# First transfers in a new order, first weights in halves, matmuls on ones at the start, and early small stages at later windows

## The chip, the cores and the metric

The kernel runs on one core of a Trainium2 chip. The metric is the device time of one execution in microseconds (us). A difference of less than about 0.2% (5 us here) cannot be told from no change with this kernel.

## What is computed

Two transformer blocks over 256 tokens of width 2048, in float32. The part that the change touches is the start of the first block: the product of the memory tokens with `w_mem_kv`, and the first of the products of the tokens with `w_in`.

```python
xn = rms_norm(h, attn_norm_g)
proj = xn @ w_in
(gq, gk, gv, gg, ga, fq, fk, fv, fg, ff, mq, mg) = jnp.split(proj, _split_points(), axis=-1)
log_a = jax.nn.log_sigmoid((ga @ gla_a_w2 + gla_a_b)) / GLA_TAU
mn = rms_norm(mem, mem_norm_g)
mk, mv = jnp.split(mn @ w_mem_kv, 2, axis=-1)
mk = rms_norm(mk.reshape(B, mem.shape[1], MEM_HEADS, HEAD_DIM), mem_k_norm_g)
```

After it come three kinds of attention, an output product, a feed-forward block (`w_up`, `w_down`), and the second block with a bidirectional recurrence and a convolutional feed-forward. All of these are the same before and after the change.

## The kernel before

All large products run as a sequence of **windows**. A window is 128 x 1024 floats of weights (512 KB), and there are 856. Each weight tile and each activation is split into a high and a low part: ScalarE (ACT) copies `raw` into `w_high` (L1034), VectorE (DVE) subtracts to get `w_low` (L1325), and TensorE (PE) makes three products of them, high x high, high x low and low x high. A window of the kind "tokens" has 12 matmuls, at L754, L755 and L756. The activations of the memory tokens (`in_mem_t`) and of the tokens (`in_x_t`) are split in the same way, two chunks of 128 features at a time, by the stage `act_split`: ACT at L1047, DVE at L1356. There are eight such stages for each.

A plan, written out by hand in `plan_inputs`, says what each engine does around each window. `put_early(w, ...)` and `put(w, ...)` place a stage at window w, before or after the split of the weights of window w + 5. `walk` gives this order to every engine, and every engine runs its own part of it strictly in that order, with semaphores between them. So a stage that waits holds up everything behind it on its engine. The split of window s on ACT waits until window s - 5 is done; the load of window w on the queue of SyncE (SP) waits until the low part of window w - 6 is made, since `raw` has six slots.

The stages that matter here, all once:

- `constants`: small conversions on ACT (L1299 to L1307) and DVE, from loads that wait at `const_loaded`.
- `stat_in` for `mem` and for `x`: two squares of 128 x 2048 with a sum on ACT (L1067), a small DVE step (L1333), and a power on GpSimd (POOL, L686) that gives `rstd`. For `x` it needs the load of H (`h_loaded`).
- `copy_job` (`mv`, ACT L1092), and `head_square` and `head_norm` of `mk`: ACT L1121, then on DVE a reduction (L1408), a small step (L1333), a wait for POOL (L696), two small steps (L1412) and two products (L1418).
- `split_small`: high and low part of the narrow weights `w_small`, ACT L1133 and DVE L1424. Then `small_product` on PE, 48 matmuls at L818.
- `diagonal_rstd` (DVE L1379) and, some windows on, `rows` on PE (one matmul, L809), which needs `diag_made` of it.
- `head_turn` of `mk` (eight transposes, L800), `small_evict` (DVE), and `decay_product` (four matmuls on PE, L828), then the logarithms and a cumulative sum.

Windows 0 to 7 make `mv`, 8 to 15 make `mk`, and from 16 on eight windows each make `fq`, `fk` and so on.

Of the kernel before, what the change touches and what calls it, by code (L numbers as in the profile page):

```python
# [6 lines left out]
F32 = mybir.dt.float32  # L7
# [14 lines left out]
AHEAD = 5  # L22
DFF = 4 * D
# [169 lines left out]
def plan_inputs(p):  # L193
# [6 lines left out]
    p.put(4, "constants")  # L200
    p.put(8, "stat_in", "mem")
    p.put_early(12, "copy_job", mv.buf, "mv", "mem")
# [3 lines left out]
    p.put(16, "stat_in", "x")  # L206
    p.put(18, "small_product")
    p.put(19, "head_turn", "mkT", "mk_g")
    p.put(19, "diagonal_rstd", "x")
    p.put(21, "rows")  # L210
    p.put(22, "small_evict")
    p.put(23, "decay_product")
    p.put(24, "log_sigmoid", "decay")
    p.put(25, "finish_decay")
    p.put(26, "log_sigmoid", "fox")
    p.put(27, "fox_cumsum")
    for name, col in (("fq", FQ), ("fk", FK), ("fv", FV), ("fg", FG), ("mq", MQ), ("mg", MG), ("gq", GQ),
# [7 lines left out]
        if name in ("fq", "fk", "mq"):  # L225
            p.put_early(j.end, "head_square", j.buf, "x")
            p.put(j.end, "head_norm", j.buf, "x")
            p.put(j.end + 4, "head_turn", {"fq": "qTf", "fk": "kTf", "mq": "qTm"}[name], name + "_g")
# [253 lines left out]
def build(nc, d, out):  # L482
    ctx = ExitStack()
    with ctx:
# [3 lines left out]
        def sem(name):  # L488
            return ctx.enter_context(nc.semaphore(name))
# [91 lines left out]
        in_loaded = {n: [sem(f"{n}_loaded{i}") for i in range(4)] for n in ("mem", "x")}  # L581
# [34 lines left out]

        block = ctx.enter_context(nc.Block())

        @block.sync
        def _(sp):  # L620
            cut = VEC["out_g"][0]
            first = [lambda i=i: sp.dma_start(in_t["mem"][:, 4 * i:4 * i + 4, :],
                                              d["mem_t"][:, 4 * i:4 * i + 4, :]).then_inc(in_loaded["mem"][i], 16)
                     for i in range(4)]
# [10 lines left out]
            sp.dma_start(ident[:, :], d["ident"]).then_inc(const_loaded, 16)  # L635
            sp.dma_start(vec[:, cut:VECS], d["vecs"][:, cut:VECS]).then_inc(const_loaded, 16)
            load(4)
            load(5)
            sp.dma_start(sibling_raw, d["sibling"]).then_inc(const_loaded, 16)
            sp.dma_start(causal_raw, d["causal"]).then_inc(const_loaded, 16)  # L640
# [1185 lines left out]
```

## Time and profile before

| | before |
|---|---|
| median of 3 runs | 2538.05 us (2536.02 to 2539.41) |
| profiled execution, device time | 2539.18 us |
| span of the profiled execution, first to last instruction | 2537.4 us |
| PE busy | 2509.7 us, 99% of the span |
| DVE busy | 1667.2 us, 66% |
| ACT busy | 1232.5 us, 49% |

The profile gives the busy time of each engine, the waits, and every instruction with its start and length from the beginning of the span. The granted clock is that of TensorE: 1.00 is 2.4 GHz, 0.50 is 1.2 GHz. Matmuls overlap in the records (a record of 0.39 us every 0.227 us), so the distance between starts is what one costs. The same holds for ACT and DVE: a split of 1.06 us on ACT is followed by the next instruction after 0.95 us.

### The profile page before, as it was taken

The page shows a single profiled execution, that of the slowest core. Times are in us where ns is not written, and L with a number is a line of the kernel's source. Part 1 is how long each engine was busy: PE and PEld are TensorE (multiplying, and loading weights), DVE is VectorE, ACT ScalarE, POOL GpSimd, SP SyncE. Part 2 cuts the span into 40 slices and gives each one's busy share as a digit, 9 for nine tenths or more (in the row PEclk, how much of TensorE's full clock was granted, in tenths as well). Part 3 has the DMA queues.
Part 4 walks back from the last instruction along what each step waited for, and adds up shares of the span by engine and source line. Part 5 has one row for each costly group of instructions (what it writes and reads, how often), then busy time and mean ns, then how long its engine had stood idle before and what let it go on. Part 6 is the DMA issues. An engine that isn't in the chain of part 4 may idle for free.

```text
span 2537.4 us, 35187 instructions
## 1 busy us (share of the span) xinstructions
PE 2509.7 (99%) x14534; PEld 2137.7 (84%) x14534; DVE 1667.2 (66%) x1813; ACT 1232.5 (49%) x1466; POOL 28.6 (1%) x26
## 2 busy tenths in 40 slices
PE   8999999999999999999999999999999999999998
PEld 6878888888888888888888888888888888888886
DVE  6645766555565555555677777775776777777777
ACT  7645344444443443445545454544555444444443
POOL 0100000000000000000000000000000000000000
PEclk9999999999999999999999999999999999999999
DMA  9445445555556555555555455555465555555553
GB/s 379 155 137 166 158 157 175 183 191 192 191 190 192 190 191 193 189 191 183 179 163 170 163 170 163 169 181 184 160 206 189 192 188 190 194 191 186 188 189 127
DMA packets 127488, 465.79 MB, mean 184 GB/s; under 512 B 14272, under 2 KB 14528, under 8 KB 126432
## 3 DMA queue, kind: packets, MB, share of 16 engines
q1 hardware_dynamic: 127328, 463.54, 55.6%
q8 instruction: 115, 1.88, 0.3%
q14 instruction: 45, 0.37, 0.0%
HBM read 461.38 MB, written 2.10 MB: 183 GB/s over the span
## 4 chain that ended last, share of the span: by engine, by line
PE 92%; issue 3%; DMA 2%; DVE 2%; ACT 1%; DVEq 0%; SPq 0%; POOL 0%; ACTq 0%; POOLq 0%
PE job L765 30%; PE job L772 15%; PE job L754 14%; PE job L756 14%; PE job L755 14%; DMA raw<-in_weights 1%; DMA M<-in_x_t 1%; PE att L957 1%; PE att L900 1%; PE att L788 0%; DVE w_low L1325 0%; PE att L800 0%; PE att L977 0%; PE att L868 0%; PE att L995 0%
## 5 line engine op out<-in xcount | busy, mean ns | idle before, releaser
L1325 DVE TENSOR_TENSOR w_low<-raw,w_high 128x1024 fp32r<-128x1024 f32 x856 | 1041.9, 1223 | 705.9 <-ACT w_high L1034 704.1
L1034 ACT ACTIVATE w_high<-raw 128x1024 fp32r<-128x1024 f32 x856 | 902.8, 1057 | 887.4 <-PE job L756 487.1
L765 PE MATMUL job<-actA,w_high 128*128 128x512 f32 x3328 | 835.7, 393 | 0.1
L765 PEld LDWEIGHTS job<-actA,w_high 128*128 128x128 f32 x3328 | 599.4, 189 | 108.3 <-issue 0.3
L772 PEld LDWEIGHTS job<-actA,w_low 128*128 128x128 f32 x3328 | 454.0, 190 | 32.6
L754 PE MATMUL job<-w_high,actB 128*128 128x512 f32 x1184 | 463.0, 391 | 10.3 <-DVE w_low L1325 9.9
L772 PE MATMUL job<-actA,w_low 128*128 128x256 f32 x3328 | 464.0, 282 | 0.0
L755 PE MATMUL job<-w_low,actB 128*128 128x512 f32 x1184 | 461.6, 390 | 0.0
L756 PE MATMUL job<-w_high,actB 128*128 128x512 f32 x1184 | 461.4, 390 | 0.0
L754 PEld LDWEIGHTS job<-w_high,actB 128*128 128x128 f32 x1184 | 222.9, 188 | 57.1 <-DVE w_low L1325 10.5
L756 PEld LDWEIGHTS job<-w_high,actB 128*128 128x128 f32 x1184 | 222.7, 188 | 46.4
L755 PEld LDWEIGHTS job<-w_low,actB 128*128 128x128 f32 x1184 | 222.8, 188 | 45.3
L754 PE MATMUL job<-w_high,actA 128*128 128x512 f32 x576 | 231.3, 402 | 0.0
L756 PE MATMUL job<-w_high,actA 128*128 128x512 f32 x576 | 225.4, 391 | 0.0
L755 PE MATMUL job<-w_low,actA 128*128 128x512 f32 x576 | 225.2, 391 | 0.0
L1225 ACT ACTIVATE slots<-job 128x512 f32<-128x512 f32 x102 | 60.7, 596 | 146.0 <-PE job L772 146.0
L756 PEld LDWEIGHTS job<-w_high,actA 128*128 128x128 f32 x576 | 108.5, 188 | 23.4
L754 PEld LDWEIGHTS job<-w_high,actA 128*128 128x128 f32 x576 | 108.6, 189 | 22.9 <-issue 0.3
L755 PEld LDWEIGHTS job<-w_low,actA 128*128 128x128 f32 x576 | 108.6, 189 | 20.9
L1512 DVE TENSOR_TENSOR slots<-job,slots 128x512 f32<-128x512 f32 x102 | 70.4, 690 | 81.2 <-ACT slots L1225 81.0
L1201 ACT ACTIVATE M<-slots 128x1024 f32<-128x1024 f32 x28 | 32.3, 1153 | 69.3 <-DVE slots L1552 69.3
L1276 ACT ACTIVATE slots<-slots,vec 128x256 f32<-128x256 f32 x88 | 37.6, 498 | 25.1 <-DVE slots L1520 25.1
(206 smaller groups left out, 1174.4 us busy)
## 6 DMA issues: line engine op xcount, KB each, us to landing
raw<-in_weights SPq DMA_DIRECT2D x856, 512.0 KB, 3.4
M<-in_mem_t SPq DMA_DIRECT2D x4, 512.0 KB, 7.5
slots<-in_mem SPq DMA_DIRECT2D x2, 1024.0 KB, 14.6
M<-in_x_t SPq DMA_DIRECT2D x4, 512.0 KB, 14.0
H<-in_x SPq DMA_DIRECT2D x1, 2048.0 KB, 15.1
out<-H SPq DMA_DIRECT2D x8, 256.0 KB, 3.2
slots<-in_w_small SPq DMA_DIRECT2D x1, 1024.0 KB, 13.9
slots<-in_post_mix_g SPq DMA_DIRECT2D x1, 1024.0 KB, 4.7
```

What stands on the lines that cost most here:

```text
L754: nc.tensor.matmul(to, ah, w_high[:, slot, cols], start=begins and cc == 0, stop=False)
L755: nc.tensor.matmul(to, ah, w_low[:, slot, cols], start=False, stop=False)
L756: mm = nc.tensor.matmul(to, al, w_high[:, slot, cols], start=False, stop=ends and cc == job.per - 1)
L765: nc.tensor.matmul(J[job.buf][:, x, :], w_high[:, slot, cols], act_both[job.act][:, c, :, :].rearrange("p a t -> p (a t)"), start=begins a ...
L772: mm = nc.tensor.matmul(J[job.buf][:, x, T:2 * T], w_low[:, slot, cols], act_high[job.act][:, c, :], start=False, stop=ends and cc == job. ...
L900: mm = nc.tensor.matmul(att[:, head % 2, at:at + 64], gla_head(gla["KS"], head, tok), hview(gla_head(gla["QP"], head, tok), m)[:, :, 1, :] ...
L1034: nc.scalar.activation(w_high[:, s % AHEAD, :], raw[:, s % RAW_SLOTS, :], ACT.Copy)\
L1201: nc.scalar.activation(to, crossed(2, 0, 1024, m), ACT.Copy).then_inc(S["keys_set"], 1)
L1225: nc.scalar.activation(by_feature(JOIN[to][:, half_ * COLS:(half_ + 1) * COLS]), J[buf][:, :, T:2 * T], ACT.Copy).then_inc(S["low_copied"], 1)
L1276: ins = nc.scalar.activation(to[:, x * T:(x + 1) * T], z_conv[:, x * T:(x + 1) * T], ACT.Copy, scale=conv_w(which, b, x, 1))
L1325: nc.vector.tensor_tensor(w_low[:, s % AHEAD, :], raw[:, s % RAW_SLOTS, :], w_high[:, s % AHEAD, :].bitcast(F32), ALU.subtract).then_inc(l ...
L1512: nc.vector.tensor_tensor(x, J[buf][:, :, 0:T], x, ALU.add).then_inc(S["joined"], 1)
```

## The change

Nothing is computed differently. The change has five parts.

1. **Loads on SP.** The memory activations come in eight pieces of 256 KB instead of four of 512 KB, one ahead of each of the windows 0 to 7. The gains (`vec`, 16 KB) are loaded from ACT's queue. The rows of `mem` come after the weights of windows 8 and 10 instead of 6 and 7, the four pieces of `in_x_t` after 11 to 14 instead of 12 to 15, the constants after 15 instead of among the first four windows, `w_small` after 17 instead of 9, and H in two halves after 19 and 20 instead of whole after 17.
2. **First weights in halves.** Window 0 is loaded, split and waited for in two halves of 512 columns (`first_loaded`, `first_high`, `first_low`).
3. **PE on ones.** Before window 0, PE makes 12 matmuls 128 x 128 of `ones` with itself into a bank that nobody reads.
4. **The splits of `x`** stand at windows 9 to 16 instead of 7 to 14.
5. **Small stages later.** `constants` 4 to 14, `stat_in mem` 8 to 9, `copy_job mv` 12 to 13, `split_small` 15 to 19, `stat_in x` 16 to 20, `diagonal_rstd` 19 to 21, `rows` 21 to 22, `head_turn mk` 19 to 22, `small_product` 18 to 23, `small_evict` 22 to 24, `decay_product` 23 to 26, and what follows by 3. `head_norm` of `mk` stays at 15. The `head_turn` of `fq`, `fk` and `mq` come one window later.

```diff
@@ plan_inputs
     for i in range(KC // 2):
         p.put_early(i - AHEAD, "act_split", "mem", i)
-        p.put_early(7 + i, "act_split", "x", i)
+        p.put_early(9 + i, "act_split", "x", i)
-    p.put(15, "split_small")
     p.put(15, "head_norm", mk.buf, "mem")
-    p.put(18, "small_product")
-    p.put(19, "diagonal_rstd", "x")
-    p.put(21, "rows")
+    p.put(19, "split_small")
+    p.put(20, "stat_in", "x")
+    p.put(21, "diagonal_rstd", "x")
+    p.put(22, "rows")
+    p.put(22, "head_turn", "mkT", "mk_g")
+    p.put(23, "small_product")
@@ sync
-            sp.dma_start(vec[:, 0:cut], d["vecs"][:, 0:cut]).then_inc(gains_loaded, 16)
-            for w in range(4):
-                first[w]()
-                load(w)
+            memory(0)
+            sp.dma_start(raw[:, 0, 0:COLS], d["weights"][0][:, 0:COLS]).then_inc(first_loaded, 16)
+            sp.dma_start(raw[:, 0, COLS:2 * COLS], d["weights"][0][:, COLS:2 * COLS]).then_inc(raw_loaded[0], 16)
+            for w in range(1, 6):
+                memory(w)
                 load(w)
@@ tensor
                 if job.kind == "tokens":
-                    pe.wait_ge(low_ready, w + 1)
+                    if w > 0:
+                        pe.wait_ge(low_ready, w + 1)
                     for cc, c in enumerate(chunks):
+                        if w == 0:
+                            pe.wait_ge(*((first_low, 1) if cc == 0 else (low_ready, 1)))
@@
+            pe.wait_ge(ones_set, 1)
+            for _ in range(WARM):
+                nc.tensor.matmul(att[:, 3, 0:P], ones[:, :], ones[:, :], start=True, stop=True)
@@ scalar
+            act.dma_start(vec[:, 0:cut], d["vecs"][:, 0:cut]).then_inc(gains_loaded, 16)
@@ scalar, split of window 0 (vector likewise, into first_low and low_ready)
+                if s == 0:
+                    act.wait_ge(first_loaded, 16)
+                    nc.scalar.activation(w_high[:, 0, 0:COLS], raw[:, 0, 0:COLS], ACT.Copy).then_inc(first_high, 1)
+                    act.wait_ge(raw_loaded[0], 16)
+                    nc.scalar.activation(w_high[:, 0, COLS:2 * COLS], raw[:, 0, COLS:2 * COLS], ACT.Copy)\
+                        .then_inc(high_ready, 1)
+                    return
```

On DVE, before, between the split of window 20 and the diagonal. The `L1325` with x2 makes the low parts of windows 19 and 20, L1424 is `split_small`, L1408 to L1418 is `head_norm` of `mk`, the L1325 behind it is window 21, and the L1333 with `in_sums_x` is `stat_in x`:

```order
L1356 SCALAR_TENSOR_TENSOR actA<-M,vec,actA 128x256 x2
L1325 TENSOR_TENSOR w_low<-raw,w_high 128x1024 x2
L1424 TENSOR_TENSOR actB<-slots,actB 128x8x256
L1408 TENSOR_REDUCE sums<-slots 128x8
L1333 TENSOR_SCALAR msq<-sums 128x8
L1412 TENSOR_SCALAR sums<-rstd,rstd_mem 128x4 x2
L1418 TENSOR_TENSOR slots<-job,sums 128x512 x2
L1325 TENSOR_TENSOR w_low<-raw,w_high 128x1024
L1333 TENSOR_SCALAR msq<-in_sums_x 128x2
```

The same place in the changed kernel (L1357 is the low part of a window, here 20, then 21 to 24, 25 and 26; L1388 is the last `act_split` of `x`, L1456 is `split_small`, L1411 the diagonal):

```order
L1357 TENSOR_TENSOR w_low<-raw,w_high 128x1024
L1440 TENSOR_REDUCE sums<-slots 128x8
L1365 TENSOR_SCALAR msq<-sums 128x8
L1444 TENSOR_SCALAR sums<-rstd,rstd_mem 128x4 x2
L1450 TENSOR_TENSOR slots<-job,sums 128x512 x2
L1388 SCALAR_TENSOR_TENSOR actA<-M,vec,actA 128x256 x2
L1357 TENSOR_TENSOR w_low<-raw,w_high 128x1024 x4
L1456 TENSOR_TENSOR actB<-slots,actB 128x8x256
L1357 TENSOR_TENSOR w_low<-raw,w_high 128x1024
L1365 TENSOR_SCALAR msq<-in_sums_x 128x2
L1357 TENSOR_TENSOR w_low<-raw,w_high 128x1024
L1411 TENSOR_SCALAR diag<-ident,rstd_x 128x128 x2
```

The last split of `x` now stands behind `head_norm`, and `split_small` four windows further on, close ahead of the diagonal.

On PE, before, the end of window 18, then `small_product`, then the start of window 19:

```order
L754 MATMUL job0<-w_high,actA 128x512
L755 MATMUL job0<-w_low,actA 128x512
L756 MATMUL job0<-w_high,actA 128x512
L818 MATMUL att<-actA,actB 128x256 x48
L754 MATMUL job0<-w_high,actA 128x512
```

On PE in the changed kernel, the end of window 22, then `rows` and `head_turn` of `mk`, then the start of window 23, behind which `small_product` (L831) follows:

```order
L767 MATMUL job0<-w_high,actA 128x512
L768 MATMUL job0<-w_low,actA 128x512
L769 MATMUL job0<-w_high,actA 128x512
L822 MATMUL att<-diag,ones 128x256
L813 MATMUL att<-ident,slots 128x128 x8
L767 MATMUL job0<-w_high,actA 128x512
```

So `small_product` no longer stands ahead of windows 19 to 23, but behind them, and `rows` is now ahead of it.

## Rows read from the trace of the kernel before

**Rows 1.** The page: busy time of the engines, share of the span, instructions.

```profile
PE 2509.7 (99%) x14534; PEld 2137.7 (84%) x14534; DVE 1667.2 (66%) x1813; ACT 1232.5 (49%) x1466; POOL 28.6 (1%) x26
```

**Rows 2.** Timeline of the start: start us, us, engine, line, what [idle before <-releaser].

```profile
1.18 0.42 SPq L622 DMA_DIRECT2D M<-in_mem_t  x1
...
6.18 0.91 ACT L1047 ACTIVATE actB<-M,vec 128x256 fp32r<-128x256 f32 x2 [3.96 <-DMA M<-in_mem_t]
...
9.93 0.79 PE L754 MATMUL job<-w_high,actB 128*128 128x512 f32 x1 [9.93 <-DVE w_low L1325]
...
10.12 1.06 ACT L1034 ACTIVATE w_high<-raw 128x1024 fp32r<-128x1024 f32 x1 [0.70 <-DMA raw<-in_weights]
...
14.67 0.40 PE L754 MATMUL job<-w_high,actB 128*128 128x512 f32 x1
```

**Rows 3.** Timeline of ACT, 31 to 60 us.

```profile
31.57 0.29 ACT L1299 ACTIVATE ident<-ident 128x128 bf16<-128x128 f32 x1
...
34.51 0.23 ACT L1307 ACTIVATE lb<-lb 128x32 f32<-128x32 f32 x1
...
39.74 0.91 ACT L1047 ACTIVATE actA<-M,vec 128x256 fp32r<-128x256 f32 x2 [1.49 <-DMA M<-in_x_t]
...
43.26 1.90 ACT L1067 ACTIVATE slots<-slots 128x2048 f32<-128x2048 f32 x1
...
47.19 0.90 ACT L1047 ACTIVATE actA<-M,vec 128x256 fp32r<-128x256 f32 x2
47.99 1.05 ACT L1034 ACTIVATE w_high<-raw 128x1024 fp32r<-128x1024 f32 x1
48.94 0.89 ACT L1047 ACTIVATE actA<-M,vec 128x256 fp32r<-128x256 f32 x2
...
58.99 1.24 ACT L1121 ACTIVATE slots<-job,rstd_mem 128x512 f32<-128x512 f32 x2
```

**Rows 4.** Timeline of DVE, 63 to 77 us.

```profile
63.02 2.29 DVE L1424 TENSOR_TENSOR actB<-slots,actB 128x2048 fp32r<-128x2048 f32 x1 [0.58 <-ACT actB L1133]
65.22 1.21 DVE L1408 TENSOR_REDUCE sums<-slots 128x8 f32<-128x1024 f32 x1
...
68.40 0.36 DVE L1412 TENSOR_SCALAR sums<-rstd,rstd_mem 128x4 f32<-128x4 f32 x2 [1.76 <-POOL rstd L696]
68.80 1.29 DVE L1418 TENSOR_TENSOR slots<-job,sums 128x512 f32<-128x512 f32 x2
70.00 1.22 DVE L1325 TENSOR_TENSOR w_low<-raw,w_high 128x1024 fp32r<-128x1024 f32 x1
71.14 0.16 DVE L1333 TENSOR_SCALAR msq<-in_sums_x 128x2 f32<-128x2 f32 x1
...
76.45 0.48 DVE L1379 TENSOR_SCALAR diag<-ident,rstd_x 128x128 f32<-128x128 f32 x2
```

**Rows 5.** Timeline of POOL, and of PE around its small stages.

```profile
71.38 1.60 POOL L686 TENSOR_TENSOR rstd_x<-msq,half 128x2 f32<-128x2 f32 x1 [3.01 <-DVE msq L1333]
...
65.36 6.01 PE L818 MATMUL att<-actA,actB 128*128 128x256 f32 x48 [1.11 <-DVE actB L1424]
...
86.86 1.96 PE L828 MATMUL att<-slots 32*128 32x256 f32 x8 [0.52 <-issue]
...
100.70 0.39 PE L754 MATMUL job<-w_high,actA 128*128 128x512 f32 x1
...
101.38 1.03 PE L800 MATMUL att<-ident,slots 128*128 128x128 f32 x8
...
1789.61 3.26 PE L788 MATMUL att<-ident,H 128*128 128x128 f32 x16 [3.78 <-DVE H L1655]
```

**Rows 6.** Stretches: us, busy time by engine, granted clock, DMA share, GB/s.

```profile
35.00:40.00 5.00, 5.00 (x24) 4.14 (x23) 3.22 (x8) 2.38 (x3) 0.00 (x0) 1.00 1.03 410
88.00:92.00 4.00, 4.00 (x12) 2.97 (x11) 3.38 (x6) 0.59 (x1) 0.00 (x0) 0.64 0.48 176
1790.00:1792.00 2.00, 2.00 (x12) 2.00 (x11) 2.00 (x6) 1.25 (x4) 0.00 (x0) 0.50 0.00 0
```

More of the change, by code:

```diff
@@ L198, in plan_inputs @@
         p.put_early(i - AHEAD, "act_split", "mem", i)
-        p.put_early(7 + i, "act_split", "x", i)
-    p.put(4, "constants")
-    p.put(8, "stat_in", "mem")
-    p.put_early(12, "copy_job", mv.buf, "mv", "mem")
+        p.put_early(9 + i, "act_split", "x", i)
+    p.put(14, "constants")
+    p.put(9, "stat_in", "mem")
+    p.put_early(13, "copy_job", mv.buf, "mv", "mem")
     p.put_early(15, "head_square", mk.buf, "mem")
-    p.put(15, "split_small")
     p.put(15, "head_norm", mk.buf, "mem")
-    p.put(16, "stat_in", "x")
-    p.put(18, "small_product")
-    p.put(19, "head_turn", "mkT", "mk_g")
-    p.put(19, "diagonal_rstd", "x")
-    p.put(21, "rows")
[L211 to L216, printed above, removed]
+    p.put(19, "split_small")
[4 more added lines that the diff above has]
+    p.put(23, "small_product")
+    p.put(24, "small_evict")
+    p.put(26, "decay_product")
+    p.put(27, "log_sigmoid", "decay")
+    p.put(28, "finish_decay")
+    p.put(29, "log_sigmoid", "fox")
+    p.put(30, "fox_cumsum")
     for name, col in (("fq", FQ), ("fk", FK), ("fv", FV), ("fg", FG), ("mq", MQ), ("mg", MG), ("gq", GQ),
@@ L227, in plan_inputs @@
             p.put(j.end, "head_norm", j.buf, "x")
-            p.put(j.end + 4, "head_turn", {"fq": "qTf", "fk": "kTf", "mq": "qTm"}[name], name + "_g")
+            p.put(j.end + 5, "head_turn", {"fq": "qTf", "fk": "kTf", "mq": "qTm"}[name], name + "_g")
         elif name in ("fv", "gv0", "gv1"):
@@ L580, in build @@
         high_ready, low_ready, window_done = sem("high_ready"), sem("low_ready"), sem("window_done")
-        in_loaded = {n: [sem(f"{n}_loaded{i}") for i in range(4)] for n in ("mem", "x")}
+        in_loaded = {n: [sem(f"{n}_loaded{i}") for i in range(k)] for n, k in (("mem", 8), ("x", 4))}
+        first_loaded, first_high, first_low = sem("first_loaded"), sem("first_high"), sem("first_low")
         mem_rows_loaded = sem("mem_rows_loaded")
@@ L620, in _, with memory @@
         def _(sp):
[L621 to L624, printed above, removed]
+            def memory(i):
+                sp.dma_start(in_t["mem"][:, 2 * i:2 * i + 2, :],
+                             d["mem_t"][:, 2 * i:2 * i + 2, :]).then_inc(in_loaded["mem"][i], 16)
             def load(w):
@@ L629, in load @@
                 sp.dma_start(raw[:, w % RAW_SLOTS, :], d["weights"][w]).then_inc(raw_loaded[w % RAW_SLOTS], 16)
-            sp.dma_start(vec[:, 0:cut], d["vecs"][:, 0:cut]).then_inc(gains_loaded, 16)
-            for w in range(4):
-                first[w]()
-                load(w)
[L635 to L640, printed above, removed]
+            memory(0)
[3 more added lines that the diff above has]
+                memory(w)
+                load(w)
             for w in range(6, PLAN.windows):
+                if w < 8:
+                    memory(w)
                 load(w)
-                if w in (6, 7):
-                    rows = slice((w - 6) * P, (w - 5) * P)
-                    sp.dma_start(in_rows["mem"][w - 6], d["mem"][rows, :]).then_inc(mem_rows_loaded, 16)
-                elif w in (12, 13, 14, 15):
-                    i = w - 12
+                if w in (8, 10):
+                    i = (w - 8) // 2
+                    sp.dma_start(in_rows["mem"][i], d["mem"][i * P:(i + 1) * P, :]).then_inc(mem_rows_loaded, 16)
+                elif w in (11, 12, 13, 14):
+                    i = w - 11
                     sp.wait_ge(S["low_made"], KC // 2)
@@ L1323, in split @@
             def split(w, s):
+                if s == 0:
+                    for half_, made, signal in ((slice(0, COLS), first_high, first_low),
+                                                (slice(COLS, 2 * COLS), high_ready, low_ready)):
+                        dve.wait_ge(made, 1)
+                        nc.vector.tensor_tensor(w_low[:, 0, half_], raw[:, 0, half_],
+                                                w_high[:, 0, half_].bitcast(F32), ALU.subtract).then_inc(signal, 1)
+                    return
                 dve.wait_ge(high_ready, s + 1)
```

20 lines of the change are left out of this document (14 added, 6 removed).

## The prediction

> **What bounds the kernel now.** I read the page first, then the waits of PE, then the timelines of ACT and DVE in the first 105 us, since only this stretch changes. PE is busy for 2509.7 of 2537.4 us [rows 1], so nothing in the loads or splits can bring more than what PE loses in the touched stretch. It loses there: 9.93 us until the first matmul, and 2.0 us more right behind it: window 0 begins at 9.93 and window 1 only at 14.67, while 12 matmuls at full speed take 12 x 0.227 = 2.72 us (three starts lie between 100.70 and 101.38) [rows 2, 5]. Then 1.11 us ahead of `small_product`, 0.52 us ahead of `decay_product` [rows 5], and a granted clock of 0.64 in the 4 us behind it, 4 x 0.36 = 1.4 us of full speed, about 1.7 us with its end just after 92 us [rows 6]. The reader is to see two more things. First, the DMA engines are full in the stretch from 35 to 40 us as in those around it (share 1.03 at 410 GB/s [rows 6]), so a load comes when the bytes ahead of it are through. Second, ACT and DVE run without a pause from the first piece of `in_x_t` at 39.74 us on [rows 3, 4]: they do not follow PE there, they lead it by little.
>
> **The front.** The first memory piece is issued one issue (0.42 us) earlier and holds 0.26 MB less, 0.65 us at 0.41 MB/us [rows 2, 6]: ACT begins at 6.18 - 0.42 - 0.65 = 5.1 us. ACT 0.91 us, then DVE's part (as long), then half a low part (0.65 us, half of 1.22 and a little): PE starts at about 7.5 us instead of 9.93. The bounds are 6.9 us (the first piece lands with less delay, since the queue is empty) and 8.3 us (small pieces bring nothing). The weights of window 1 come behind 1.57 MB instead of 2.11 MB: ACT begins on them at 10.12 - 0.42 - 1.3 = 8.4 us, and their low part is made 2.3 us later, at 10.7 us [rows 2, 4]. If the 12 matmuls on ones have raised the clock, window 0 is done by 10.2 us and window 1 starts at 10.7; if not, it starts at up to 7.5 + 12 x 0.43 = 12.7 us. Before it was 14.67. So PE gains 2.0 to 4.0 us here, and 4.0 is what I take. Their own cost is nothing: they stand in a time in which PE has no operands. If the clock stays low all the same, the next part shows that this is covered up to 2 us.
>
> **The middle: a new wait at window 21.** What comes later is set by ACT and DVE, and I add up their work from a load. The weights of window 14 have 13.6 MB up to their end (memory 2.1, 15 windows 7.9, rows of `mem` 2.1, three pieces of `in_x_t` 1.6). Before, the first piece of `in_x_t` had 13.6 MB too, constants and `w_small` included, and ACT began on it at 39.74 [rows 3]; 0.42 us earlier is 39.3. From there ACT has no gap up to the split of window 20: six splits of windows 14 to 19 at 0.95 (47.99 to 48.94), six of `x` at 0.80 (47.19 to 47.99), two squares of `mem` 3.93 (43.26 to 47.19), `copy_job` and `head_square` 1.14 each (two activations of 128 x 512, as in the row at 58.99), constants 3.1 (31.57 to 34.74) [rows 3]: 5.7 + 4.8 + 3.9 + 2.3 + 3.1 = 19.8. The split of window 20 starts at 59.1 and DVE's part of it at 60.2. Now DVE: 1.14 (70.00 to 71.14), the reduction and the small step 1.42, the wait for POOL 1.8, `L1412` and `L1418` 1.6, the last split of `x` 0.8, the low part of window 21 1.23 [rows 4]: 8.0 us, so 68.2 us. PE can be at window 21 at 10.7 + 20 x 2.72 = 65.1 us. It waits there for about 3.1 us. Before, `small_product` (6.01 us on PE [rows 5]) stood at window 18 and gave DVE this time; in the changed kernel nothing stands there. That is also why the clock of the first windows hardly counts: up to 3.1 us lost ahead of window 21 are lost in this wait. With DMA at 0.42 MB/us the wait is about 1 us shorter, with a gap in the transfers 1 us longer; I keep 1 and 4 us as ends.
>
> **The middle: a new wait at `rows`.** From the end of the low part of window 21, DVE makes those of windows 22, 23, 24 (3.4), `split_small` 2.2, window 25 (1.14), the small step of `stat_in x` 0.2, then waits for POOL (1.7, [rows 5]), with window 26 inside that time, and the diagonal 0.48 [rows 4]: 9.1 us, so 77.3 us. `rows` stands on PE behind window 22, which ends at 68.2 + 5.4 = 73.6. PE waits for 3.7 us. Queued behind it are `head_turn`, windows 23 on and `small_product`; all of it shifts. Its start does not depend on PE at all as long as PE comes by 77.3, and this makes it the term that sets the sum. It could be lower by 1 us if DVE's gaps close, or higher by 1.
>
> **The sum.** From 77.3: `rows` 0.43, `head_turn` 0.9, window 23 2.72, `small_product` 6.0, windows 24 and 25 5.4, `decay_product` 1.7 to 2.0: window 26 starts at 94.6. The waits ahead of `small_product` and `decay_product` are gone, since their operands have been ready for a window or more. Before, window 26 started 24 matmuls ahead of the transposes at 101.38, at 95.9 us [rows 5]. So of 4.0 us at the start, 1.1 and 0.5 us of waits and 1.7 us of clock, together 7.3 us, only 1.3 us are left. Against this stands the clock behind the new wait. After the wait of 3.78 us at 1789.61 the granted clock was 0.50 in 1790 to 1792, and 16 transposes took 3.26 us where 8 take 1.03 [rows 5, 6], 1.2 us more; nearest to my 3.7 us is this row, not the one of 1.11 us. I take 1.3 us, with 0 and 2.5 as ends. The sum is 0.0 us: 2539.18 us for an execution like the profiled one, whose span is 2537.4. Its time is 1.1 us above the median of three, which is within their spread, so I forecast the median of 2538.05, rounded to **2538.1 us**, between 2536.0 and 2540.2 for this case. The rest (H in two halves at 19 and 20, constants at 15, the later `head_turn`) I cost at nothing: the bytes up to H are 20.4 MB, through at about 56 us, and the squares need it at 67 us; the cover would be gone if transfers were 10 us late.
>
> **A rule of the skill.** The trace shows 410 GB/s with pieces of 512 KB and more queued one behind the other [rows 6]. The Trainium skill, DMA: Bandwidth & Descriptors, section Bandwidth, says to batch transfers to at least 1 MiB for 75% of peak, and its fit in the section Anatomy of one DMA has about 2.0 us fixed per transfer. By that rule the five additional pieces of 256 KB would be an estimated 10 us of transfers late, if nothing overlapped, and the kernel slower; the trace speaks against it for queued 512 KB, and has no 256 KB piece of activations. By the same page, section Issuing engines are not separate DMA queues, the gains on ACT's queue save only SP's issue; this is what I have taken.
>
> **The rivals.**
> - *The waits do not come* (ACT and DVE keep ahead of PE). Then 7.3 us are gained, 2530.8 us. For it: ACT was idle for 1.49 us just before 39.74 [rows 3], so there is slack early on. Against: the sum above has no gap to give back, and the wait at `rows` follows from DVE's own work alone. 0.08, and this is the only case that is faster by over 0.2%.
> - *The waits come, and the clock does not fall after them*, or they are a microsecond shorter: 1.3 to 3.5 us are gained, 2534.5 to 2536.8 us. 0.27.
> - *Small pieces are slow.* The change has five more transfers for the same bytes up to window 7 (four for the memory, one for window 0). If each adds one transfer's delay that nothing covers, some 1.3 us (an estimate: of the 5.0 us from the issue at 1.18 to the first use at 6.18, 1.3 us is what 0.52 MB take, and of the other 3.7 us about a third [rows 2]), window 14 comes 6.5 us later. ACT, DVE, both waits and all behind them shift by as much: 2538.1 + 6.5 = 2544.6 us. It makes the kernel slower from a delay of 1.3 us on, and by over 0.2% from 5. Against it: transfers overlap in the trace, share 1.03. This is also what the rule above would lead to. 0.05.
> - *The clock falls twice*, after window 21 or `decay_product` as well: 1.5 to 3 us more, 2539.6 to 2541.1 us, within 0.2%. 0.10.
> - *The ones do nothing*, or the clock has fallen again by 7.5 us. Window 1 starts at up to 12.7, window 21 could start at 67.1, and waits until 68.2 as before. The time is the forecast's; so this can't be told from the total, only from the rows.
>
> **Chances.** Forecast 0.50, with the rivals above 0.08, 0.27, 0.05 and 0.10. "0.2%" is 5 us, about what a measurement can tell: faster 0.08, same 0.87, slower 0.05. The range leaves out the first and third rival and half of the edges: 2534.0 to 2541.5.
>
> **What would show it.** First matmul of window 0 at 7.5 us, window 1 at 10.7 to 12.7. PE's longest waits after the start: 1 to 4 us at L767 on the low part of window 21, near 65 us, and 3 to 4 us at L822 (`rows`) on the diagonal, near 74 us; no wait at L831 and L841. A granted clock near 0.5 for some microseconds after about 77 us. Window 26 at 94 to 96 us, and everything later shifted by the same small amount. The prediction is wrong if either wait is under 1 us, if ACT has gaps between window 14 and 20, or if the weights of window 14 land later than 41 us.

## The result and the profile after

| | before | after |
|---|---|---|
| median of 20 runs each | 2537.53 us (2535.95 to 2539.41) | 2541.97 us (2539.14 to 2543.32) |
| ratio after / before | | 1.0016, 95% interval 1.0010 to 1.0023 |
| profiled execution, device time | 2539.18 us | 2542.41 us |
| its span | 2537.4 us | 2540.6 us |

The changed kernel is slower by 4.4 us, 0.17%. That is inside the 0.2% that the prediction called "the same", but the interval excludes no change, and the median lies 0.5 us above the stated range of 2534.0 to 2541.5. The prediction of 2538.1 us was wrong by 3.9 us.

The page of the changed kernel, busy time of the engines, answers to [rows 1]:

```profile
PE 2515.2 (99%) x14558; PEld 2142.2 (84%) x14558; DVE 1667.1 (66%) x1814; ACT 1233.2 (49%) x1467; POOL 28.6 (1%) x26
```

PE is busy for 5.5 us more. 4.96 us of it are the new matmuls on ones, in a time that was idle before. So the busy time alone does not tell what became slower. The waits do.

The waits of PE in the changed kernel (engine, line, releaser: us in total, times, longest):

```profile
PE att L801 <- DVE H L1687: 3.8, 1, 3.8
PE att L822 <- DVE diag L1411: 3.3, 1, 3.3
PE job L767 <- DVE w_low L1357: 2.7, 2, 1.5
PE att L854 <- ACT slots L1153: 1.3, 1, 1.3
...
PE job L767 <- DVE w_low L1353: 0.9, 1, 0.9
```

The first is the wait of 3.78 us in [rows 5], which the change does not touch. The next three are new in the place where they stand. The waits ahead of `small_product` and `decay_product` [rows 5] are gone, as forecast. The row at L854 is the one that the prediction does not have.

The timeline of PE in the changed kernel, at the places where these waits are. Columns as in [rows 2]. L767 opens windows 0, 1 and 21, L822 is `rows`, L813 `head_turn`, L831 `small_product`, L854 the logits of an attention:

```profile
1.03 4.96 PE L1034 MATMUL att<-ones 128*128 128x128 f32 x24 [1.03 <-POOL ones L684]
6.90 0.50 PE L767 MATMUL job<-w_high,actB 128*128 128x512 f32 x1 [0.91 <-DVE w_low L1353]
...
11.37 0.50 PE L767 MATMUL job<-w_high,actB 128*128 128x512 f32 x1 [1.46 <-DVE w_low L1357]
...
67.38 0.50 PE L767 MATMUL job<-w_high,actA 128*128 128x512 f32 x1 [1.27 <-DVE w_low L1357]
...
76.45 0.70 PE L822 MATMUL att<-diag,ones 128*128 128x256 f32 x2 [3.33 <-DVE diag L1411]
76.96 1.90 PE L813 MATMUL att<-ident,slots 128*128 128x128 f32 x8
...
103.75 1.03 PE L813 MATMUL att<-ident,slots 128*128 128x128 f32 x8
...
214.90 1.03 PE L813 MATMUL att<-ident,slots 128*128 128x128 f32 x8
217.27 1.13 PE L854 MATMUL att<-slots 128*128 128x256 f32 x4 [1.34 <-ACT slots L1153]
```

The start is near the forecast: 6.90 and 11.37 us, forecast 7.5 and 10.7, before 9.93 and 14.67 [rows 2]. The two waits came where they were forecast, and were smaller: 1.27 us at window 21 (forecast 3.1), and 3.33 us at `rows`, which starts at 76.45 us (forecast 3.7 us and 77.3).

The timelines of ACT and DVE in the changed kernel show where both waits come from. This is ACT at the splits of the weights of windows 14 and 20:

```profile
38.51 1.06 ACT L1058 ACTIVATE w_high<-raw 128x1024 fp32r<-128x1024 f32 x1 [0.70 <-DMA raw<-in_weights]
...
58.31 1.05 ACT L1058 ACTIVATE w_high<-raw 128x1024 fp32r<-128x1024 f32 x1
```

This is DVE in the stretch of [rows 4]: the low part of window 20, then behind `head_norm` and the last split of `x` four low parts, `split_small` (L1456), the low part of window 25, the diagonal (L1411):

```profile
59.39 1.22 DVE L1357 TENSOR_TENSOR w_low<-raw,w_high 128x1024 fp32r<-128x1024 f32 x1 [0.84 <-ACT w_high L1058]
...
66.10 4.62 DVE L1357 TENSOR_TENSOR w_low<-raw,w_high 128x1024 fp32r<-128x1024 f32 x4
70.64 2.29 DVE L1456 TENSOR_TENSOR actB<-slots,actB 128x2048 fp32r<-128x2048 f32 x1
72.85 1.22 DVE L1357 TENSOR_TENSOR w_low<-raw,w_high 128x1024 fp32r<-128x1024 f32 x1
...
75.86 0.48 DVE L1411 TENSOR_SCALAR diag<-ident,rstd_x 128x128 f32<-128x128 f32 x2 [0.59 <-POOL rstd_x L696]
```

ACT begins window 14 at 38.51 us (forecast 39.3) and window 20 at 58.31 (forecast 59.1). The 19.8 us between them are what the prediction added up. From 59.39 to 75.86 us DVE stands still only for POOL, 1.76 us in `head_norm` and 0.59 us ahead of the diagonal.

Stretches of the changed kernel, columns as in [rows 6]:

```profile
10.00:20.00 10.00, 8.63 (x38) 7.12 (x39) 9.91 (x16) 9.52 (x17) 0.00 (x0) 1.00 1.03 408
...
75.00:80.00 5.00, 3.55 (x14) 3.19 (x15) 1.89 (x4) 1.49 (x2) 0.83 (x1) 0.70 0.85 306
80.00:85.00 5.00, 5.00 (x34) 4.56 (x33) 0.34 (x1) 2.22 (x4) 0.00 (x0) 0.96 0.08 28
...
165.00:170.00 5.00, 5.00 (x19) 4.01 (x19) 0.69 (x1) 1.33 (x5) 0.00 (x0) 0.66 0.17 67
```

A granted clock of 0.70 and then 0.96 over 5 us each is 0.30 x 5 + 0.04 x 5 = 1.7 us of full speed lost behind `rows`. It is seen in the instructions too: eight transposes take 1.90 us at 76.96 and 1.03 us at 103.75. The second stretch with a low clock, at 165 us, stands behind no wait, and costs 0.34 x 5 = 1.7 us.

**Where the two profiled executions part.** The `head_turn` of `fq` stands one window later in the changed kernel, so its 103.75 us compare with 101.38 + 2.72 = 104.10 [rows 5]: the changed kernel is ahead by 0.35 us. At the logits at 214.55 before and 217.27 after, it is behind by 2.72 us. In between lie the low clock at 165 us (1.7) and the wait of 1.34 us.

### The profile page after: what moved, and what is told of

Read it like the earlier page. It is cut to its first block, busy times and chain, and to the rows that moved or that the text cites. A ratio compares the mean times of both kernels' runs of the same rounds, so it can differ in the third digit from the quotient of the medians.

```text
span 2540.6 us, 35243 instructions
## 1 busy us (share of the span) xinstructions
PE 2515.2 (99%) x14558; PEld 2142.2 (84%) x14558; DVE 1667.1 (66%) x1814; ACT 1233.2 (49%) x1467; POOL 28.6 (1%) x26
## 4 chain that ended last, share of the span: by engine, by line
PE 93%; issue 4%; DVE 1%; ACT 1%; DMA 0%; POOL 0%; SPq 0%; DVEq 0%; ACTq 0%; POOLq 0%
PE job L778 30%; PE job L785 15%; PE job L767 15%; PE job L769 14%; PE job L768 14%; PE att L970 1%; PE att L913 1%; PE att L801 0%; PE att L813 0%; PE att L990 0%; PE att L881 0%; DVE w_low L1357 0%; PE att L854 0%; PE att L1008 0%; PE att L1005 0%
## 5 line engine op out<-in xcount | busy, mean ns | idle before, releaser
L1357 DVE TENSOR_TENSOR w_low<-raw,w_high 128x1024 fp32r<-128x1024 f32 x855 | 1040.7, 1224 | 709.5 <-ACT w_high L1058 707.7
L767 PE MATMUL job<-w_high,actB 128*128 128x512 f32 x1184 | 462.2, 390 | 2.6 <-DVE w_low L1357 1.5
L767 PEld LDWEIGHTS job<-w_high,actB 128*128 128x128 f32 x1184 | 222.3, 188 | 49.4 <-DVE w_low L1357 1.9
L767 PE MATMUL job<-w_high,actA 128*128 128x512 f32 x576 | 231.9, 403 | 1.3 <-DVE w_low L1357 1.3
L767 PEld LDWEIGHTS job<-w_high,actA 128*128 128x128 f32 x576 | 108.7, 189 | 24.5 <-DVE w_low L1357 1.7
```

The lines of the kernel that those rows point to most:

```text
L767: nc.tensor.matmul(to, ah, w_high[:, slot, cols], start=begins and cc == 0, stop=False)
L1357: nc.vector.tensor_tensor(w_low[:, s % AHEAD, :], raw[:, s % RAW_SLOTS, :], w_high[:, s % AHEAD, :].bitcast(F32), ALU.subtract).then_inc(l ...
```

## The experiments

Each kernel was compared with the kernel before on the same chip. "Before" is 2538.29 us for `turn4`, `rows24`, `both` and `start_only`, 2537.77 for `no_ones`, `whole0`, `fill14` and `mended`, and 2537.96 for `mended_late`, `before_again` and `after_again`. The 95% interval of each difference reaches about 2.3 us to either side, so a step of 1 or 2 us between two variants is not shown by their medians alone.

### The wait at L854, and the one at `rows`

`turn4` puts the three later `head_turn`s back by a window:

```diff
-            p.put(j.end + 5, "head_turn", ...)
+            p.put(j.end + 4, "head_turn", ...)
```

> The changed kernel with the head_turn of fq, fk and mq back at four windows after the end of their job, all else as in the change. Theory 1 (the 1.34 us wait of PE at L854 near 217 us is made by the transposes of mq standing in the same window, 60, as the first logits of the memory attention): the wait is gone, the time is the before's +2.9 to +3.3 us instead of +4.4. Rival (ACT is late there for another reason, and the wait only moves): no difference, +4.4 us.

`rows24` places `rows` behind two more windows and `small_product`:

```diff
-    p.put(22, "rows")
+    p.put(24, "rows")
-    p.put(24, "small_evict")
+    p.put(25, "small_evict")
```

> The changed kernel with rows at window 24 instead of 22 and small_evict at 25 instead of 24, so that small_product stands ahead of rows on PE. Theory 1 (the wait of 3.3 us at L822 costs its length and the half clock behind it another 1.4 us): both are gone, 4.7 us less than the change, so the before's -0.3 us. Theory 2 (the wait is real, but DVE and ACT are behind by then and PE waits a few windows later instead, at small_product or at L841): 0 to 2 us less, so +2.4 to +4.4 us. Theory 3 (the clock falls anyway, at another place): 3.3 us less, +1.1 us.

`both` has both edits:

> The two edits together (head_turn at +4; rows at 24, small_evict at 25). If the two costs are separate they add: 1.3 + 4.7 = 6.0 us less than the change, the before's -1.6 us. If the 1.3 us wait follows from how late ACT is and not from the place of the transposes, -0.3 us.

Measured: `turn4` 2541.26 us, +3.0 (ratio 1.0009, 1.0000 to 1.0018). `rows24` 2539.87 us, +1.6 (1.0006, 0.9996 to 1.0015). `both` 2537.37 us, -0.9 (0.9998, 0.9989 to 1.0007).

PE in `turn4` at the place of the 1.34 us: there is no wait in the brackets behind L854 any more.

```profile
217.39 1.02 PE L854 MATMUL att<-slots 128*128 128x256 f32 x4
```

The reason lies in the plan. The job of `mq` ends at window 55, so its `head_turn` with j.end + 5 stands at window 60, and so do the first logits of the memory attention, which read what ACT (L1153) makes of this `head_turn`. PE must wait for a step of ACT that takes 1.10 us and starts (at 216.12 us in the changed kernel) only when PE's own transposes are done. One window earlier, 2.7 us of matmuls cover it. `turn4` is nearer to the kernel before than the change is by 1.4 us. The two intervals overlap, so the size rests on the row of 1.34 us, with which it agrees. The profiled execution of `turn4` reaches these logits no earlier than the changed kernel (217.39 against 217.27 us), though the wait is gone: its low clock behind `rows` lasts longer, and another stretch, from 175 to 185 us, has 0.77 and 0.88.

The waits of PE in `rows24`:

```profile
PE job L767 <- DVE w_low L1357: 2.5, 2, 2.2
...
PE att L841 <- issue: 0.5, 1, 0.5
```

The wait at L822 is gone. Of the 4.7 us that this was to save (3.3 of wait and 1.4 of clock), 2.8 arrive. 0.5 us are a new wait at `decay_product` (L841), and the clock falls at other places: it was granted at 0.85 and 0.81 from 65 to 75 us, behind a longer wait at window 21 (2.25 us), at 0.66 from 95 to 100, and at 0.85 and 0.80 from 140 to 150. The two edits together take the kernel from 4.4 us above the kernel before to 0.9 below. So the two waits, with the clock behind them, hold its whole loss, and this step of 5.3 us is clear of both intervals. That `both` is hardly better than the kernel before shows that something still takes the gain of the start. In its profile PE waits for 1.56 us at window 21 and for 0.52 us at `decay_product`, and the clock is low behind the second (0.90 and 0.76 from 90 to 100 us) and again from 140 to 150 us (0.67 and 0.98): 0.5 + 1.2 + 1.75 = some 3.4 us of full speed.

### The start alone

`start_only` is the kernel before with the new start: the first weights in halves, eight pieces for the memory, the gains on ACT's queue, and the ones. Loads and stages from window 6 on stand where they stood before:

```diff
-            sp.dma_start(vec[:, 0:cut], d["vecs"][:, 0:cut]).then_inc(gains_loaded, 16)
-            for w in range(4):
-                first[w]()
+            memory(0)
+            sp.dma_start(raw[:, 0, 0:COLS], d["weights"][0][:, 0:COLS]).then_inc(first_loaded, 16)
+            sp.dma_start(raw[:, 0, COLS:2 * COLS], d["weights"][0][:, COLS:2 * COLS]).then_inc(raw_loaded[0], 16)
+            for w in range(1, 6):
+                memory(w)
```

> The kernel before with only the start of the change: memory in eight pieces (the last two ahead of the constants), window 0 in halves, 12 matmuls on ones, gains from ACT's queue; all stages and all other loads stay as before. Theory 1 (what is gained at the start is given back at the next place where PE waits for ACT and DVE, since these follow the loads): window 1 starts at 11.4 us, 3.3 us earlier, and of this 0 to 1.5 us are left, the rest is in longer waits near window 13 and ahead of small_product: before -0.7 us. Rival (the gain at the start passes through to the end, and the stages alone make the change slow): before -3.3 us.

Measured: 2538.14 us, -0.15 (0.9999, 0.9990 to 1.0008). PE in this kernel, windows 0 and 1, one of the three later windows that wait, and `small_product`:

```profile
6.92 0.50 PE L762 MATMUL job<-w_high,actB 128*128 128x512 f32 x1 [1.32 <-DVE w_low L1347]
...
10.81 0.50 PE L762 MATMUL job<-w_high,actB 128*128 128x512 f32 x1 [0.83 <-DVE w_low L1351]
...
28.55 0.50 PE L762 MATMUL job<-w_high,actB 128*128 128x512 f32 x1 [1.13 <-DVE w_low L1351]
...
64.75 6.01 PE L826 MATMUL att<-actA,actB 128*128 128x256 f32 x48 [1.05 <-DVE actB L1450]
```

Window 1 starts 3.86 us earlier than in [rows 2], `small_product` 0.61 us earlier than in [rows 5]. So 3.2 of the 3.9 us are gone 54 us later, given back piece by piece in waits for low parts that ACT and DVE had not yet made.

### Does the start matter in the changed kernel?

`no_ones` leaves the ones out. `whole0` leaves them out and loads and splits window 0 as a whole:

```diff
-WARM = 12
+WARM = 0
```

> The changed kernel without the 12 matmuls on ones, all else the same. Theory 1 (the first windows run ahead of what DVE can supply at window 21, so what they lose is taken out of the wait there, and the diagonal that rows waits for comes at the same time): window 0 at half clock, window 1 at 12 to 12.7 us instead of 11.4, the wait at window 21 shorter by as much, the diagonal at 75.9 us, and the time the change's within 0.5 us. Rival (the ones give what they seem to): 1.5 to 2 us more than the change.

```diff
-            sp.dma_start(raw[:, 0, 0:COLS], d["weights"][0][:, 0:COLS]).then_inc(first_loaded, 16)
-            sp.dma_start(raw[:, 0, COLS:2 * COLS], d["weights"][0][:, COLS:2 * COLS]).then_inc(raw_loaded[0], 16)
+            load(0)
```

> The changed kernel without the ones and with window 0 loaded, split and waited for as a whole; loads and stages as in the change. PE starts about 1 to 1.5 us later (8 us) and at half clock, window 1 at up to 13 us. Theory 1 (only loads, ACT and DVE set the time up to rows): the diagonal again at 75.9 us, within 0.3, and the time the change's within 0.7 us. Rival: 2.5 to 3.5 us more than the change.

Measured: `no_ones` 2542.68 us, +4.9 (1.0015, 1.0006 to 1.0024). `whole0` 2540.73 us, +3.0 (1.0010, 1.0001 to 1.0019). Window 0 begins at 7.17 us in the one and at 7.95 in the other. PE in `no_ones`, window 21 and `rows`:

```profile
67.35 0.49 PE L767 MATMUL job<-w_high,actA 128*128 128x512 f32 x1 [1.26 <-DVE w_low L1357]
...
76.41 1.19 PE L822 MATMUL att<-diag,ones 128*128 128x256 f32 x2 [3.35 <-DVE diag L1411]
```

And PE in `whole0`, at `rows`:

```profile
76.98 0.67 PE L818 MATMUL att<-diag,ones 128*128 128x256 f32 x2 [3.33 <-DVE diag L1393]
```

However PE starts, `rows` starts at 76.4 to 77.0 us. In `no_ones` window 21 starts at 67.35 us and `rows` at 76.41, within 0.04 us of the changed kernel: DVE sets both. In `whole0` PE comes so late that there is no wait at window 21 at all, and the wait at `rows` is as long as in the change. `whole0`, whose first window is the later one, came out 1.4 us nearer to the kernel before than the change, not further from it, with overlapping intervals. Its profile has a full clock from 75 to 85 us despite the wait of 3.33 us, and 0.87 and 0.79 from 140 to 150 us, where PE does not wait. One profile doesn't tell whether that is usual for it. Why it is not slower stays open.

### The clock behind the wait at `rows`

`fill14` puts 14 matmuls on ones ahead of `rows`, so that PE works while it would wait:

```diff
+                if n.at("turned") == 0:
+                    for _ in range(14):
+                        nc.tensor.matmul(att[:, 3, 0:P], ones[:, :], ones[:, :], start=True, stop=True)
```

> The changed kernel with 14 more matmuls 128x128 of ones directly ahead of the wait at rows (14 x 0.213 = 3.0 us at full clock, inside the wait of 3.3 us). The wait stays, only PE is busy in it. Theory 1 (the idle stretch itself lowers the clock behind it, and that costs 1.4 us): no slow stretch near 77 us, 1.0 to 1.5 us less than the change. Rival (the clock behind it falls for another reason, as it does at other places): no difference, or 0.3 us more, since the fill just outlasts the wait.

Measured: 2540.27 us, +2.5 (1.0007, 0.9998 to 1.0016). PE at window 21 and around `rows`:

```profile
68.14 0.50 PE L767 MATMUL job<-w_high,actA 128*128 128x512 f32 x1 [1.81 <-DVE w_low L1360]
...
69.18 0.63 PE L768 MATMUL job<-w_low,actA 128*128 128x512 f32 x1
...
75.34 3.29 PE L821 MATMUL att<-ones 128*128 128x128 f32 x28
78.46 0.60 PE L825 MATMUL att<-diag,ones 128*128 128x256 f32 x2
78.89 1.04 PE L813 MATMUL att<-ident,slots 128*128 128x128 f32 x8
```

The stretches of `fill14` from 70 to 80 us, columns as in [rows 6]:

```profile
70.00:75.00 5.00, 5.00 (x18) 3.97 (x17) 5.00 (x6) 2.97 (x3) 0.01 (x1) 0.74 0.91 288
75.00:80.00 5.00, 5.00 (x43) 4.78 (x41) 2.66 (x4) 1.47 (x3) 1.59 (x1) 1.00 0.83 299
```

Behind the filled place the clock is 1.00, and the transposes take 1.04 us instead of 1.90. The median is 1.9 us lower than the change's, with overlapping intervals. But the profiled execution is not the clean case. Behind the wait of 1.81 us at window 21 the clock had already fallen: matmuls start 0.43 us apart from 69.18 to 72.17 us (granted 0.92 from 65 to 70 us and 0.74 from 70 to 75, 1.7 us in sum). So PE came to the place of the wait at 75.34 us, some 2.4 us later than in the changed kernel. The diagonal starts on DVE at 76.63 and takes 0.48 us, so without the fill PE would have waited for some 1.9 us and not 3.3. And the 14 matmuls outlast this by over a microsecond, since `rows` starts only at 78.46. The profile therefore shows a full clock behind a filled place, and a low clock that came earlier instead. That the idle time of 3.3 us itself brings the low clock down on what follows agrees with four profiles (below) and not with `whole0`. It is not shown by this pair.

### Which low clocks belong to every execution?

`before_again` and `after_again` are the two kernels, unchanged, profiled once more on one chip.

> The kernel before once more, for its profile alone: does the slow stretch of the clock at 89 to 92.5 us come in every execution? Theory A (it follows from the wait of 0.52 us and the four matmuls on 32 rows ahead of it): it is there again. Theory B (whether it comes depends on when the execution starts against the chip's own rhythm): it is missing or elsewhere, and the span is 1.5 to 1.7 us shorter or the same accordingly.

> The changed kernel once more, for its profile alone. The waits at window 21 (1.0 to 1.8 us), rows (3.3) and the logits (1.3) are there again. The slow stretch behind rows is there again by both theories (3.3 us idle), the one at 165.7 us by theory A, and missing or at another place by theory B.

Measured: 2538.43 and 2541.88 us, spans 2536.6 and 2540.1. The stretch of [rows 6] with 0.64, in `before_again`:

```profile
88.00:92.00 4.00, 4.00 (x18) 3.05 (x18) 3.57 (x6) 0.71 (x2) 0.00 (x0) 1.00 0.46 152
```

The stretches of `after_again` behind `rows` and at 165 us:

```profile
75.00:80.00 5.00, 3.31 (x12) 2.96 (x13) 2.13 (x4) 0.76 (x2) 1.07 (x1) 0.59 0.79 279
80.00:85.00 5.00, 5.00 (x23) 4.18 (x22) 0.00 (x0) 1.84 (x3) 0.00 (x0) 0.73 0.17 65
...
165.00:170.00 5.00, 5.00 (x25) 3.71 (x24) 0.69 (x1) 1.40 (x5) 0.00 (x0) 1.00 0.31 105
```

The low clock at 88 us before and the one at 165 us after are missing in the second execution of the same kernel. The one behind the wait at `rows` is in both profiles of the changed kernel, in `turn4` and in `no_ones`, and costs 1.7 us in one and 0.41 x 5 + 0.27 x 5 = 3.4 us in the others (0.53 and 0.78 in `turn4`, 0.53 and 0.79 in `no_ones`).

All low clocks between 20 and 230 us, added up in stretches of 5 us, make a plainer picture than any one of them. They cost nothing in `before_again`, `start_only`, `mended` and `mended_late`, 1.7 us in before, `whole0` and `fill14`, 3.4 us in after, `after_again`, `no_ones` and `both`, and 5.2 us in `turn4` and 5.1 us in `rows24`. The kernels with the new waits lose as much as before or more, though not always right behind a wait.

This pair gives the cleaner balance, since from 20 us on neither has a low clock in the first 230 us but the one behind `rows`. PE in `before_again`, at the `head_turn` of `fq`, the logits at L841, and the old wait at the end:

```profile
99.59 1.03 PE L800 MATMUL att<-ident,slots 128*128 128x128 f32 x8
...
212.77 1.02 PE L841 MATMUL att<-slots 128*128 128x256 f32 x4
...
1787.87 3.65 PE L788 MATMUL att<-ident,H 128*128 128x128 f32 x16 [3.78 <-DVE H L1655]
```

The same three places in `after_again`:

```profile
105.24 1.03 PE L813 MATMUL att<-ident,slots 128*128 128x128 f32 x8
...
217.23 1.13 PE L854 MATMUL att<-slots 128*128 128x256 f32 x4 [1.34 <-ACT slots L1153]
...
1792.39 3.44 PE L801 MATMUL att<-ident,H 128*128 128x128 f32 x16 [3.78 <-DVE H L1687]
```

105.24 - (99.59 + 2.72) = 2.9 us are lost up to the `head_turn`, 4.5 us up to the logits, and still 4.5 us at 1790 us, about the 4.4 us between the medians. In this pair the whole loss arises up to the logits: 2.9 us up to the `head_turn` of `fq`, where `rows` and the low clock behind it lie (less what the start gained), and 1.5 us where the wait of 1.34 us is. The spans differ by only 3.5 us. The low clock behind the wait of 3.78 us is longer in `before_again` (0.70 and 0.62 from 1785 to 1795 us) than in `after_again` (0.78 and 0.88 from 1790 to 1800 us), and this has no part in the change.

### A version with the waits mended, and what the start is worth in it

`mended` keeps the new start and the new loads and places the stages by who waits for them: the constants go behind the stretch in which ACT and DVE are short of time, and `rows` behind `small_product`.

```diff
-    p.put(14, "constants")
+    p.put(17, "constants")
-    p.put(22, "rows")
+    p.put(24, "rows")
-    p.put(24, "small_evict")
-    p.put(26, "decay_product")
+    p.put(25, "small_evict")
+    p.put(27, "decay_product")
-            p.put(j.end + 5, "head_turn", ...)
+            p.put(j.end + (4 if name == "mq" else 5), "head_turn", ...)
```

The logarithms and the cumulative sum behind `decay_product` follow it by one window.

> The changed kernel with four edits: rows at 24 and small_evict at 25; decay_product at 27 and what follows each one later; constants at 17 instead of 14, behind the splits that window 21 waits for; head_turn of mq at +4, those of fq and fk left at +5. No waits at window 21 (1.3 to 1.6 us), rows (3.3), decay_product (0.5) and the first logits of the memory attention (1.3) are expected; one of about 0.5 us at the head_turn of fk near 120 us. Against the kernel with rows24 and turn4 (0.9 us faster than before) this is 2.1 us less, so the before's -3.0 us; -4.5 us if a slow stretch of the clock goes with the waits. If the wait at window 21 only moves on, -1.5 us.

`mended_late` is `mended` without the ones and with window 0 as a whole, as in `whole0`.

> The mended kernel without the ones and with window 0 whole: the slow start of whole0 ahead of the mended stages. Theory 1 (what is gained at the start was lost only because the waits at window 21 and at rows took it; with these gone the start counts): window 1 at 13 us instead of 11.4 or less, and 1.0 to 2.0 us more than the mended kernel, so the before's -3.7 to -2.7 us. Rival (the start never counts, since ACT and DVE follow the loads): the mended kernel's time within 0.5 us, the before's -4.7 us.

Measured: `mended` 2533.03 us (2531.46 to 2534.58), -4.7 (0.9980, 0.9971 to 0.9989), faster than both kernels. `mended_late` 2534.53 us, -3.4 (0.9986, 0.9977 to 0.9995). The waits of PE in `mended` that stand in the touched stretch, besides that of the ones:

```profile
PE job L767 <- DVE w_low L1353: 1.3, 1, 1.3
...
PE att L813 <- issue: 0.2, 1, 0.2
```

DVE in `mended`, the low parts of windows 21 and 22, and the diagonal:

```profile
63.60 2.36 DVE L1357 TENSOR_TENSOR w_low<-raw,w_high 128x1024 fp32r<-128x1024 f32 x2
...
77.03 0.48 DVE L1411 TENSOR_SCALAR diag<-ident,rstd_x 128x128 f32<-128x128 f32 x2
```

PE in `mended`, `small_product` and `rows`:

```profile
74.27 5.92 PE L831 MATMUL att<-actA,actB 128*128 128x256 f32 x48
...
82.77 0.59 PE L822 MATMUL att<-diag,ones 128*128 128x256 f32 x2
```

The low parts of windows 21 to 24 begin at 63.60 us, 2.5 us before the 66.10 of the changed kernel, because ACT has the constants (3.1 us) no longer ahead of them. The diagonal comes no earlier than in the changed kernel (77.03 against 75.86 us), but `rows` now needs it only at 82.77. The clock is 1.00 in all stretches of 5 us from 65 to 100. `mended_late` is 1.3 us behind `mended` (by the differences to their own chips' kernel before), with overlapping intervals. The rows say more: window 1 starts at 10.67 us in `mended` and at 13.87 in `mended_late`, and the first logits of the memory attention (L854 and L850) at 207.47 and 210.52 us. So 3.05 of the 3.2 us are still there 200 us later, while `start_only` had lost most of its gain after 54 us. In these two executions the start shows almost in full. Why the medians show less of it is not known. In the changed kernel the waits swallow it. The 4.7 us by which `mended` is faster than before compare with the 4.0 + 1.1 + 0.5 us that the prediction counted as gains beside the clock.

## Why the prediction was wrong

**The start.** Forecast 7.5 and 10.7 us, measured 6.90 and 11.37. Window 1 starts 3.3 us earlier than before and not 4.0: ACT began on its weights at 9.00 us, forecast 8.4. The start varies between executions: with the same code window 0 begins at 7.63 us in `after_again` and at 7.78 in `mended`. That the start hardly counts for the total held for the changed kernel: `start_only` gives -0.15 us, `no_ones` leaves `rows` where it is. It does not hold for `mended`, where the waits that covered it are gone.

**The small pieces.** The DMA engines moved 408 GB/s from 10 to 20 us, where the pieces of 256 KB are queued among the weights, against 410 GB/s in [rows 6]. Window 14 came 0.8 us sooner than forecast, not 6.5 us later. By the rule of at least 1 MiB per transfer that the prediction took from the Trainium skill (DMA: Bandwidth & Descriptors, section Bandwidth) it would have been an estimated 10 us late. The Trainium skill states both this rule and, in the section Anatomy of one DMA, the fixed 2.0 us from transfers that GpSimd issues; here SP issues them. The measurement decides: for transfers queued one behind another, as here, the rule does not carry over.

**The wait at window 21.** Forecast 3.1 us with ends at 1 and 4, measured 1.27, 1.02 in `after_again`, and in the variants from none (`whole0`, and the two mended ones) to 2.25. The low part was made 0.8 us sooner (67.4 and not 68.2), and PE came 1.0 us later (66.1 and not 65.1), of which 0.7 us are window 1. Since `rows` waits for DVE and not for PE, the size of this wait does not change the sum.

**The wait at `rows`.** Forecast 3.7 us at 77.3, measured 3.33 at 76.45. The mechanism, the work of ACT and DVE from the load of window 14 up to the diagonal with no gap but the waits for POOL, is right, and `no_ones` and `whole0` show its independence of PE's start.

**The clock behind it.** This term of the sum was mis-sized: "I take 1.3 us, with 0 and 2.5 as ends". It measured 1.7 us in one profile and 3.4 us in three others. The two low stretches were taken for one kind: the prediction counted 1.7 us of clock at 88 us as a gain of the change, "of 4.0 us at the start, 1.1 and 0.5 us of waits and 1.7 us of clock". But `before_again` does not have it, nor does `start_only`, whose PE order is that of before there. The profiled execution stands 1.65 us above the median of the 20 runs, 2537.53, so most executions of the kernel before seem to be without it, and a change could not gain it on the median. How often it comes was not measured.

**The step that failed** is "The rest (H in two halves at 19 and 20, constants at 15, the later `head_turn`) I cost at nothing". The later `head_turn` of `mq` cost 1.34 us of wait, and 1.5 us from mark to mark in `before_again` and `after_again` (4.46 less 2.93). The prediction looked for cover for H and never asked who reads the result of the `head_turn`, and at which window. For H the cover held: up to its end the loads are 21.5 MB and not 20.4, and ACT's squares of it start at 67.25 us with no wait ahead of them.

**The balance.** Forecast 0.0, plus 1.7 us of clock that was no gain, plus 0.4 to 2.1 us of clock behind `rows` beyond the 1.3 taken, plus 1.3 to 1.5 us for the `head_turn`: 3.4 to 5.3 us, less some 0.4 us, by which the waits and the start came out better (0.35 us ahead at the `head_turn` of `fq`, where even was forecast). Measured 4.4. The terms come from single executions, so their sum can't be tighter than this. The rival in which the clock falls twice had the right sign and ended at 2541.1 us. It meant a second fall after window 21 or `decay_product`, and the two profiles of the changed kernel have none there. But `fill14` and `rows24`, which are the changed kernel up to window 21, have one behind that wait, and `both` has one behind `decay_product`, so the rival describes some executions and was given only 0.10. The range left no room for an edit costed at nothing that is not free.

| kernel | us | difference | ratio, 95% interval |
|---|---|---|---|
| after | 2541.97 | +4.4 | 1.0016 (1.0010 to 1.0023) |
| `turn4` | 2541.26 | +3.0 | 1.0009 (1.0000 to 1.0018) |
| `rows24` | 2539.87 | +1.6 | 1.0006 (0.9996 to 1.0015) |
| `both` | 2537.37 | -0.9 | 0.9998 (0.9989 to 1.0007) |
| `start_only` | 2538.14 | -0.15 | 0.9999 (0.9990 to 1.0008) |
| `no_ones` | 2542.68 | +4.9 | 1.0015 (1.0006 to 1.0024) |
| `whole0` | 2540.73 | +3.0 | 1.0010 (1.0001 to 1.0019) |
| `fill14` | 2540.27 | +2.5 | 1.0007 (0.9998 to 1.0016) |
| `mended` | 2533.03 | -4.7 | 0.9980 (0.9971 to 0.9989) |
| `mended_late` | 2534.53 | -3.4 | 0.9986 (0.9977 to 0.9995) |

## What to carry to other kernels

A faster start is worth only what the latest operand behind it leaves: add up the work of the engines that prepare operands from the last load on, and place the stages by that sum. For each stage that a change moves, look for who reads its result and at which window. A producer and its reader in one window expose the whole step between them, and it costs nothing to see this in the plan. Read a granted clock in more than one execution before a stretch of it is counted as gain or loss, and before an experiment on it is taken as clean.

## What was not expected of the hardware

- A wait of PE of 3.3 us was mostly followed by a low clock that cost 1.7 or 3.4 us on top of its length, in four of five profiles that have it. `whole0` had 1.00 there despite a wait of the same length. Shorter waits were followed by one too in some executions: 1.81 us in `fill14` and 2.25 us in `rows24`, both at window 21.
- A low clock also comes in stretches in which PE has no wait, in some executions of a kernel and not in others: 0.64 at 88 to 92 us in one profile of before and 1.00 in the other, 0.66 at 165 to 170 in one profile of after and 1.00 in the other.
- The same holds for the first window. Behind 12 matmuls on ones, window 0 ran at full speed in the changed kernel (starts 0.23 us apart). In `after_again`, 5 to 10 us have a clock of 0.76 and 10 to 15 us 0.90, so part of it ran at 1.2 GHz, with starts 0.43 us apart. For a kernel without the ones the column of the granted clock does not show this: it has 1.00 from 10 to 15 us in the kernel before, where the matmuls of window 0 also start 0.43 us apart. There the starts have to be read. The Trainium skill, TensorE: Matmul & The Clock Gate, section What's actually happening, says that the number of slow matmuls at the start varies between runs of one kernel. These two profiles agree.
- The load of the gains on ACT's own queue became the last thing that ACT waited for at the start: 1.68 us up to 4.35 us. The row of the changed kernel:

```profile
4.35 0.91 ACT L1071 ACTIVATE actB<-M,vec 128x256 fp32r<-128x256 f32 x2 [1.68 <-DMA vec<-in_vecs]
```
